# A turned router, row-wise first projection and finer last loads in a retention, attention and routed-experts trunk

## The diff under test

- The first projection tile is split in four pieces, in turn with the four batches of transposed inputs, and TensorE goes through it weight row by weight row over four accumulators rather than accumulator by accumulator. 24 matmuls on the identity stand ahead of the first transposes.
- The high halves of the last dense tile of either stage go to other memory, so that one more ring slot is free of dense data earlier; MOE_ORDER, CROSS_RING, SPARE_SLOT and the waits of the first expert loads follow from that.
- The router's logits are computed turned: the 36 router columns stand still and 128 tokens move, both token tiles at once in two column stretches of one bank; VectorE copies the result and two matmuls turn it back.
- The first group's selection matrix is made from the ranks directly, before slots and gates are worked out.
- The last group's down weights: two tiles hold a pair of experts each with the first two row sets, and the two column halves count their two row sets on separate semaphores.

Five waits on small tables are merged into one semaphore (not shown).

```diff
@@ -70,13 +70,13 @@
-MOE_ORDER = ((6, 9, 7, 0, 1, 2, 4, 3, 5, 8), (6, 2, 5, 7, 8, 3, 0, 4, 1, 9))
+MOE_ORDER = ((6, 9, 7, 0, 1, 5, 2, 4, 3, 8), (6, 5, 4, 1, 7, 8, 2, 0, 3, 9))
 AHEAD = 1
...
 OVER_SLOT = 6
-CROSS_RING = (3, 4, 5)
+CROSS_RING = (2, 3, 4)
 CROSS_HI = 0
-SPARE_SLOT = 2
+SPARE_SLOT = 5
 N_WIN, N_WOUT, N_KV, N_WO = 12, 4, 6, 2
...
@@ -256,7 +256,7 @@
             tiles = [i for i in range(n + 1) if slots_in_order[i] == slots_in_order[n]]
-            return len(tiles) + sum(i - first in (TILES - 2, TILES - 1) for i in tiles for first in FIRST_MOE)
+            return len(tiles)
         def last_tile_in(at, end):
...
@@ -320,9 +322,28 @@
                     else lo_b[:, slots_in_order[n] - CROSS_RING[0], :])
+        hi_after = place("hi_after", WORK_AT + 16384, [P, TILE // 2], F32R)
+        hi_in_hn = place("hi_in_hn", HN_AT, [P, TILE // 2], F32R)
+        hi_in_xT = place("hi_in_xT", XT2_AT, [P, TILE // 2], F32R)
+        apart = {FIRST_WOUT + N_WOUT - 1: (hi_in_hn, hi_after), FIRST_WO + N_WO - 1: (hi_after, hi_in_xT)}
+
+        def hi_piece(n, piece):
+
+            if n in apart:
+                return apart[n][piece][:, :]
+            return hi_tile(n)[:, piece * TILE // pieces_of(n):(piece + 1) * TILE // pieces_of(n)]
+
+        def row_halves(n, rows, r):
+
+            def row(view, k, at):
+                return view.rearrange("p (k c) -> p k c", k=k)[:, at, :]
+
+            each = rows // 2
+            return row(hi_piece(n, r // each), each, r % each), row(lo_tile(n), rows, r)
+
         def split_act(act, n, parts=(0, 1)):
             if n == 0:
-                act.wait_ge(s_ring[0] if 1 in parts else s_first, 16)
+                act.wait_ge(s_first if max(parts) < 2 else s_ring[0], 16)
             if 0 in parts:
@@ -332,14 +353,14 @@
...
                 cols = slice(half * TILE // pieces_of(n), (half + 1) * TILE // pieces_of(n))
-                nc.scalar.copy(hi_tile(n)[:, cols], ring[:, slots_in_order[n], cols]).then_inc(s_hi, 1)
+                nc.scalar.copy(hi_piece(n, half), ring[:, slots_in_order[n], cols]).then_inc(s_hi, 1)
         def split_dve(dve, n, parts=(0, 1)):
...
                 nc.vector.tensor_tensor(lo_tile(n)[:, cols], ring[:, slots_in_order[n], cols],
-                                        hi_tile(n)[:, cols].bitcast(F32), ALU.subtract).then_inc(s_lo, 1)
+                                        hi_piece(n, half).bitcast(F32), ALU.subtract).then_inc(s_lo, 1)
         def split_next(split, engine, n, last):
...
@@ -633,8 +653,29 @@
         r_out_done = sem("ret_out_projected")
+        def turned_bank(i):
+
+            return i - 2 if i in (2, 3) else 2 + i % 4
+
+        def turned_pair(i):
+
+            if i < 2:
+                return quad[:, :].rearrange("p (a i c) -> p i a c", a=2, i=2)[:, i, :, 0:S]
+            return bank[turned_bank(i)].rearrange("p (a s) -> p a s", a=2)
+
         def retention_pe(pe):
-            for n in range(4):
+            w = halves(0, KD)
+            for k in range(KD):
+                if k % 2 == 0:
+                    half_ready(pe, 0, k // 2)
+                    pe.wait_ge(s_xT_dve, k // 2 + 1)
+                for hh in range(2):
+                    for half in range(2):
+                        c = (2 * hh + half) * P
+                        last = three_passes(bank[2 + 2 * half + hh][:, 0:S], [v[:, k, c:c + P] for v in w],
+                                            (x_hi[:, k, :], x_lo[:, k, :]), k == 0, k == KD - 1)
+            last.then_inc(s_used, 1)
+            for n in range(1, 4):
                 w = halves(n, KD)
@@ -645,9 +686,7 @@
...
                                 half_ready(pe, n, k // 4)
-                            if i == 0 and half == 0 and k % 2 == 0:
-                                pe.wait_ge(s_xT_dve, k // 2 + 1)
-                            last = three_passes(bank[2 + i % 4][:, half * S:(half + 1) * S],
+                            last = three_passes(bank[turned_bank(i)][:, half * S:(half + 1) * S],
                                                 [v[:, k, c:c + P] for v in w],
@@ -746,8 +785,8 @@
             for j in range(tiles):
-                w = halves(first + j, rows)
                 for r in range(rows):
+                    w = row_halves(first + j, rows, r)
                     k = j * rows + r
@@ -757,7 +796,7 @@
...
                                                 [v[:, k, t * P:(t + 1) * P] for v in lhs],
-                                                [v[:, r, nh * 512:(nh + 1) * 512] for v in w],
+                                                [v[:, nh * 512:(nh + 1) * 512] for v in w],
                                                 k == 0, k == kt - 1)
@@ -817,11 +856,11 @@
...
             for i in range(8):
-                if i % 2 == 0:
-                    dve.wait_ge(r_qk_done, i // 2 + 1)
+                if i % 2 == 0 and i > 0:
+                    dve.wait_ge(r_qk_done, i // 2)
                 else:
                     dve.wait_ge(s_used, i // 2 + 1)
-                src = bank[2 + i % 4].rearrange("p (a s) -> p a s", a=2)
+                src = turned_pair(i)
                 dst = (r_q if i < 4 else r_k)[:, i % 4, :, :]
...
@@ -896,6 +935,7 @@
...
         route_room = work[:, 16384:WORK]
+        logits_turned = m_hid[0:64 + MG + NE, 0:P]
         m = []
@@ -949,13 +989,14 @@
...
                 if part < 2:
-                    sp.dma_start(slot(at).rearrange("p (e c) -> p e c", e=PER_GROUP),
-                                 last_down[layer][:, here, part, :]).then_inc(s_ring[at], 16)
+                    e = it * PER_GROUP + 2 * part
+                    sp.dma_start(slot(at).rearrange("p (e c) -> p e c", e=2),
+                                 rows["down"][:, e:e + 2, 0:2 * D]).then_inc(s_ring[at], 16)
                     return
                 dst = slot(at).rearrange("p (e k c) -> p e k c", e=PER_GROUP, k=2)
-                for k in range(2):
+                for k, landed in enumerate((s_fine[part - 2], s_ring[at])):
                     sp.dma_start(dst[:, :, k, :], last_down[layer][:, here, 2 + k, (part - 2) * 512:(part - 1) * 512]
-                                 ).then_inc(s_ring[at], 16)
+                                 ).then_inc(landed, 16)
             if ahead:
@@ -970,10 +1011,9 @@
...
                         sp.wait_ge(s_used, FIRST_WOUT)
-                    elif at in (0, 1, 2):
-                        sp.wait_ge(s_used, FIRST_WOUT + at + 1)
                     else:
-                        sp.wait_ge(s_used, first - 1 if at == 4 else first)
+                        sp.wait_ge(s_used, {0: FIRST_WOUT + 1, 1: FIRST_WOUT + 2, 5: FIRST_WOUT + 2,
+                                            2: FIRST_WOUT + 3, 4: FIRST_WOUT + 3, 3: first, 8: first}[at])
                 elif at == 6:
@@ -981,7 +1021,7 @@
...
                 else:
-                    sp.wait_ge(s_used, {5: FIRST_WO, 3: FIRST_WO + 1, 0: FIRST_WO + 1, 4: first, 1: first, 9: first}[at])
+                    sp.wait_ge(s_used, {4: FIRST_WO, 1: FIRST_WO, 2: FIRST_WO + 1, 0: FIRST_WO + 1, 3: first, 9: first}[at])
                 load(n)
@@ -1011,18 +1051,25 @@
...
             pe.wait_ge(s_wg, layer + 1)
+            turned = [bank[2][t * 64:t * 64 + MG + NE, 0:P] for t in range(TT)]
+            for k in range(KD):
+                if k % 4 == 0:
+                    pe.wait_ge(s_xT_act, batches_done(i, 2 if k == 0 else 1, True))
+                if k == 4:
+                    pe.wait_ge(s_xT_dve, batches_done(i, 3, False))
+                for t in range(TT):
+                    last = nc.tensor.matmul(turned[t], w_route[:, k, :], xT[:, k, t * P:(t + 1) * P],
+                                            start=(k == 0), stop=(k == KD - 1))
+            last.then_inc(s["logits"], 1)
+            pe.wait_ge(s["logits"], 2)
             for t in range(TT):
-                for k in range(KD):
-                    if k % 4 == 0:
-                        b = 2 * t + k // 4
-                        if b < 3:
-                            pe.wait_ge(s_xT_act, batches_done(i, b, True))
-                        else:
-                            pe.wait_ge(s_xT_dve, batches_done(i, b, False))
-                    last = nc.tensor.matmul(bank[2 + t][:, 0:36], xT[:, k, t * P:(t + 1) * P],
-                                            w_route[:, k, :], start=(k == 0), stop=(k == KD - 1))
-                last.then_inc(s["logits"], 1)
-
+                rows = slice(t * 64, t * 64 + MG + NE)
+                last = nc.tensor.matmul(bank[3 + t][:, 0:MG + NE], logits_turned[rows, :], ident[rows, rows],
+                                        start=True, stop=True)
+            last.then_inc(s["logits"], 1)
+
+            keep_warm(4)
+            pe.wait_ge(s_chosen, layer + 1)
             keep_warm(6)
@@ -1032,7 +1079,7 @@
...
             nc.tensor.matmul(bank[5][:, 0:32], ones, A[:, 1, :], start=False, stop=True).then_inc(s["ranked"], 1)
-            keep_warm(4)
```

(94 more changed lines are left out.)

## The program it belongs to

```python
h = h + retention(rmsnorm(h), ret_w_in, ret_w_out)       # proj = xn @ w_in, 1024 x 6144; rotary on q and k
h = h + hier_moe(rmsnorm(h), ...)                        # layer 0
h = h + dilated_attention(rmsnorm(h), k_sh, v_sh, ...)   # layer 1
h = h + hier_moe(rmsnorm(h), ...)

def hier_moe(xt, ...):
    grp_logits = xt @ w_grp + b_grp                      # 4 groups
    grp = argmax(grp_logits)
    exp_logits = xt @ w_exp + b_exp                      # 32 experts, the 8 of grp are looked at
    top_v, top_i = top_k(in_grp, 2)
    gate = softmax(top_v) * softmax(grp_logits)[grp]
    # for each expert e and the tokens xk that chose it:
    hid = silu(xk @ w_gate[e]) * (xk @ w_up[e])          # 1024 x 512 each
    y = hid @ w_down[e]                                  # 512 x 1024, scaled by gate and summed per token
```

## Where the time went without the edit

| what | value |
|---|---|
| median of 3 runs (lowest to highest) | 1419.95 us (1418.52 to 1421.61) |
| profiled execution: its time / its span | 1419.25 us / 1417.3 us |
| TensorE busy | 1068.5 us, 75% |
| VectorE / ScalarE busy | 438.4 us, 31% / 343.3 us, 24% |
| read from HBM | 486.77 MB, 344 GB/s over the span |
| chain that ended last, by engine | TensorE 48%, DMA 43%, VectorE 3% |

### Its profile

The page is one execution under the profiler, slowest core; times in us unless marked ns, Lnnn a source line. Parts: engine busy times, 40 slices in busy tenths (PEclk is TensorE's granted clock), DMA queues, the critical chain, the costliest instruction groups (busy, mean ns, idle before and its releaser), DMA issues.

```text
span 1417.3 us, 15903 instructions
## 1 busy us (share of the span) xinstructions
PE 1068.5 (75%) x6788; PEld 625.6 (44%) x6788; DVE 438.4 (31%) x853; ACT 343.3 (24%) x562; POOL 65.2 (5%) x120
## 2 busy tenths in 40 slices
PE   6999999746666466666999999999756557566575
PEld 6986787312222122221788877776212212122121
DVE  5744555100101001011876666745100100001001
ACT  5333443001000010000655556543101001010010
POOL 2000000000000000000300006400000000000000
PEclk9999999978888787888999999999978888788888
DMA  9544579999999999999755547579999999999997
GB/s 341 207 168 151 200 275 379 405 428 428 429 427 427 428 428 427 428 428 400 215 188 179 179 164 184 157 291 427 429 428 428 428 428 427 427 428 427 429 428 307
DMA packets 74232, 489.00 MB, mean 345 GB/s; under 512 B 6096, under 2 KB 6304, under 8 KB 51120
## 3 DMA queue, kind: packets, MB, share of 16 engines
q1 hardware_dynamic: 69744, 480.53, 83.3%
q0 software_dynamic: 4000, 7.36, 2.6%
q10 hardware_dynamic: 416, 0.07, 0.0%
HBM read 486.77 MB, written 1.17 MB: 344 GB/s over the span
## 4 chain that ended last, share of the span: by engine, by line
PE 48%; DMA 43%; DVE 3%; SPq 2%; ACT 2%; issue 1%; POOL 0%; DVEq 0%; ACTq 0%
PE triple L1284 10%; DMA ring<-in_exp_down 10%; DMA ring<-in_exp_gate 9%; PE triple L359 7%; PE triple L361 6%; PE triple L360 6%; DMA ring<-in_exp_up 6%; DMA ring_more<-in_exp_gate 4%; DMA ring_rows<-in_exp_up 4%; PE triple L1303 2%; SPq L957 2%; DMA ring_more<-in_exp_up 2%; PE bank L359 2%; DMA ring_rows<-in_exp_down 2%; DMA ring_rows<-in_exp_gate 2%; PE bank L361 2%
## 5 line engine op out<-in xcount | busy, mean ns | idle before, releaser
L1284 PE MATMUL triple<-ring,work 128*32 128x512 f32 x1216 | 261.8, 697 | 122.7 <-DMA ring<-in_exp_up 36.9
L1284 PE MATMUL triple<-ring_more,work 128*32 128x512 f32 x528 | 201.8, 706 | 60.0 <-DMA ring<-in_exp_up 23.1
L1427 DVE TENSOR_TENSOR work<-work,triple 128x512 f32<-128x512 f32 x16 | 11.0, 688 | 514.8 <-PE triple L1284 514.8
L1284 PEld LDWEIGHTS triple<-ring,work 128*32 128x32 f32 x1216 | 65.9, 125 | 232.4 <-issue 222.3
L1436 DVE TENSOR_TENSOR h<-h,bank 128x512 f32<-128x512 f32 x64 | 44.0, 688 | 253.5 <-PE bank L1346 253.5
L1303 PE MATMUL triple<-ring,work 128*32 128x512 f32 x272 | 78.0, 780 | 53.8 <-DMA ring<-in_exp_down 24.9
L1303 PE MATMUL triple<-ring_more,work 128*32 128x512 f32 x184 | 67.3, 755 | 53.3 <-DMA ring<-in_exp_down 35.2
L1284 PEld LDWEIGHTS triple<-ring_more,work 128*32 128x32 f32 x528 | 46.4, 127 | 120.3 <-issue 112.8
L1284 PE MATMUL triple<-ring_rows,work 128*32 128x512 f32 x176 | 98.7, 720 | 0.0
L341 DVE TENSOR_TENSOR lo_b<-ring,hi_b 128x2048 fp32r<-128x2048 f32 (+1 forms) x42 | 90.8, 2186 | 17.8 <-ACT hi_b L335 17.8
L1365 ACT ACTIVATE work<-bank,gains 128x128 f32<-128x128 f32 x128 | 37.0, 368 | 232.0 <-PE bank L1211 232.0
(11 more groups left out here) (332 smaller groups left out, 1890.5 us busy)
## 6 DMA issues: line engine op xcount, KB each, us to landing
ring<-in_exp_up SPq DMA_DIRECT2D x40, 2048.0 KB, 29.8
ring<-in_exp_gate SPq DMA_DIRECT2D x39, 2048.0 KB, 29.4
ring<-in_exp_down SPq DMA_DIRECT2D x32, 2048.0 KB, 27.8
ring_more<-in_exp_down SPq DMA_DIRECT2D x21, 2048.0 KB, 28.5
ring_more<-in_exp_gate SPq DMA_DIRECT2D x20, 2048.0 KB, 25.2
ring_more<-in_exp_up SPq DMA_DIRECT2D x17, 2048.0 KB, 30.3
ring<-in_w_kv SPq DMA_DIRECT2D x12, 2048.0 KB, 8.8
ring<-in_ret_w_in SPq DMA_DIRECT2D x11, 2048.0 KB, 8.9
```

The lines of the kernel that those rows point to most:

```text
L1284: last = nc.tensor.matmul(bank[2 + kind][rows, :], m_x[:, k, rows], w[e][:, kk * FF:(kk + 1) * FF], start=(k == 0), stop=(k == KD - 1))
```

## Forecast, written ahead of the run

TensorE was taken to bound the dense stages, the DMA at 429 GB/s the expert stages. Savings of 5.5 + 2 + 4 + 2.4 = 14 us, less 1 for overlap, gave about 1407 us, range 1401 to 1413.

## Timing with the edit

About level: a run takes 0.38% less time than it did.

The changed kernel took 1413.25 us (median of 8 runs, 1410.02 to 1415.03); the kernel before took 1418.10 us (8 runs, 1416.07 to 1421.61). The ratio is 0.9962 with a 95% interval of 0.9952 to 0.9972: faster by 0.4%, or 5 us, where 13 were forecast (1419.95, the median then known, to 1407). The time lies just above the stated range.

A forecast was written before the change was run, and what follows sets the result against it.

The forecast's parts named there:

- the router: Router of each layer: logits of 3.51 us about halved by separate column stretches, selection earlier; 1 us saved in each layer.
- the start: First projection tile: row by row, TensorE works unbroken from 12.5 to 13.5 us, ending near 24.5, not 30; 5.5 us saved.
- the strongest way to the other side: Whole kernel: transposes held back 5 us, router 2 us longer per layer, slot's gain lost; about 1423 us; slower given 0.04.
- extra round trip: Router, in the case against the forecast: turning the logits costs 2 us in each layer.
- The early tile: Expert loads: one tile loaded earlier takes 4.9 us from layer 1's DMA backlog, 4 counted; little in layer 0.
- The end: After each layer's last load: one of two row sets goes ahead, longer packets help the load; 1.2 us in each layer.

## Afterwards

### Why the prediction was right in direction and wrong in size

**Main cause.** The change gains about 13 us and gives 8 to 9 of them back in matmuls that feed nothing and stand on the path: 24 on the identity ahead of the first transposes, and six on constants in each layer between the choice of experts and the rank matmul. The changed kernel took 1413.25 us; without the 24 it took 1408.97, without the six 1410.05, without either 1404.33, where the kernel before took 1417.50 beside these three. A delay there reaches the end of the kernel because the expert weights' ring of slots is full, or nearly so, when the first gate tile is used: in layer 1 the time from that first use to the end is 434.9 us to within 0.1 in four kernels whose first uses lie up to 7.9 us apart.

**The step that failed first: the router.** The prediction counted 1 us saved in each layer from turned logits and an earlier selection. In the trace the way from the first transpose behind the dense work to the gather of the tokens grew, from 11.89 to 12.60 us in layer 0 and from 11.87 to 12.59 in layer 1. What it counted is there: the logits fell from 3.51 to 1.96 us, and with the six matmuls taken away the way is 10.01 us, 1.9 shorter than before. The Trainium skill, "TensorEngine Tiling (Array Packing)", section "When to Use Tiling", proposes for a moving side of at most 64 columns to swap the two sides and lay two column tiles side by side; the trace agrees, with the 32 records of the logits in 1.96 us for 3.51. What the prediction did not read is the order in the diff. The kernel before runs its six filler matmuls ahead of the wait for the choice, where TensorE has nothing else to do; the changed one runs four there and six behind the wait, 2.86 us in the chain of both layers. Such a filler cost nothing where TensorE still waited 0.50 us behind it, as in the kernel before, and nearly its whole length once the awaited thing was there: 2.6 of 2.86 us came back when it was taken away. The Trainium skill, "TensorE: Matmul & The Clock Gate", Part 3, says that matmuls start and end strictly in program order; the trace agrees, with the rank matmul at 232.56 us, right behind the six that began at 229.86.

**The step that failed next: the start.** The prediction had TensorE work without a break from 12.5 to 13.5 us on and counted 5.5 us. It worked without a break, but from 16.47 us: the 24 identity matmuls began at 6.35 us, when the last of two small loads landed, and the transposes waited until 13.76 us for them. The dense stage ended 2.27 us earlier, not 5.5 (223.55 to 221.28). Without the 24 the first product starts at 12.55 us and the dense stage ends 5.3 us earlier than before, which is the size that was counted. The prediction named the hold-up as part of the strongest way to the other side, with 5 us, and the transposes did start 4.5 us later (13.76 for 9.29), but its sum put it at nothing. For the router it named an extra round trip there, which is not what cost the time.

**The early tile: right mechanism, wrong size.** The change lets one expert tile in each layer be loaded earlier; the prediction counted 4 us for it in layer 1 and little in layer 0. With the tile held back in both layers the kernel took 1415.59 us, so it is worth 2.3 us in all by the medians. By the landing of the last expert load, counted from the first use of a gate tile, it is worth 1.87 us in layer 1 (427.80 for 429.67) and 0.66 in layer 0. Held back, the DMA loads at 424 and 419 GB/s from 970 to 980 us, right before and at the first use, and with the early tile at 292 and 275. Against 429 GB/s that is 3.4 us of idle time for 0.2; of the 4.9 us of a tile this leaves an estimated 1.7 as gain, which agrees with the landing.

**The end.** The prediction counted 1.2 us in each layer, from less work behind the last load and from longer packets. In layer 1, TensorE's work after the last load fell from 1.97 to 1.11 us, and the time from that landing to the end from 7.82 to 7.05; in layer 0 the time from the last landing to the next transposes fell from 5.52 to 4.81. So this part gave 0.7 to 0.8 us. The loads did not clearly gain: the four last ones land 20.79 us after the last up tile before and 21.05 after the change in layer 1, 21.04 and 20.84 in layer 0. With the tile held back nothing of the gain shows in layer 1, although the last load lands 1.27 us earlier behind the first use than in the kernel before (429.67 for 430.94): there TensorE, at 0.50 of its clock from 1385 to 1390 us, had fallen behind the loads, and 9.26 us passed from the landing to the end. The new down tiles were not undone alone.

**The sum.** By the profiles, -2.27 (start) +0.71 (router) -2.52 (layer 0's experts and their end) +0.72 (router) -3.91 (layer 1's experts and their end) is -7.3 us, the difference of the two spans. The medians differ by 4.85: the profiled execution of the changed kernel was among its faster ones, that of before among its slower. That the two expert stretches come to 6.4 us, as much as was counted for the early tile and the two ends, is luck: both terms are smaller, and in each layer the last load lands another 1.3 us earlier behind the first use, with the early tile held back too (1.28 and 1.27). Part of this may be that the longer router put the first use itself 0.7 us later; no run parts it, and it is left open.

### What to carry to other kernels

Matmuls that only keep TensorE busy belong ahead of a wait whose release comes later than they end; behind the wait, or started late by a load, they delay what comes next, and the trace shows it as one row of filler between the releaser and the first useful instruction (2.86 us here). When reading a diff, put every instruction added on an in-order engine on the timeline before counting the gains. Where a ring of buffers is full before its first slot is used, the latency up to that first use counts in full or nearly so, however busy the DMA is afterwards (434.9 us from first use to end in four kernels).

### What the runs showed of the hardware that was not expected

A small load can be the late one: the gains, 8 KB, took 5.1 us from issue to landing in the changed kernel's trace, nearly as long as the 1 MB of input (5.3 us), while the 64 KB identity took 3.0. As gains and identity count on one semaphore, they held the identity matmuls, and the landing varied between profiles so that these began at 6.22, 6.35 and 7.07 us.

Without any work ahead, the 16 transposes ran in 3.65 us and the first ten products started about 0.2 us apart; behind the identity matmuls it was 1.92 us, and 0.12 us apart. A spacing of 0.21 us is that of TensorE's lower clock level: in the kernel before the same products start 0.21 us apart from 20.25 to 23.23 us, where the granted clock is 0.51 (20 to 23.5 us), and 0.12 apart from 23.60 us on, where it is 1.00. The record of the granted clock does not show this in the first microseconds: from 5 to 10 us, where the transposes begin, it reads 1.00 in the kernel without either set of filler.
